# Where attention's value products stand in a slot, and from which queues three kinds of tiles are loaded

**Profiler page.** One profiled execution on the slowest core, in us unless ns is written; L12 is line 12 of the kernel. 1 busy time (PEld: TensorE's weight loads), 2 busy tenths in 40 slices (PEclk: granted clock), 3 DMA queues, 4 the chain that ended last, 5 costly groups with the idle time before them and its releaser, 6 DMA issues.

```text
span 2373.9 us, 49325 instructions; the slowest of 8 cores (2360.2 to 2373.9 us)
## 1 busy us (share of the span) xinstructions
PE 2256.3 (95%) x15770; PEld 1288.3 (54%) x15770; DVE 1420.3 (60%) x2951; ACT 1081.8 (46%) x1650; POOL 985.4 (42%) x1579
## 2 busy tenths in 40 slices
PE   6889999999979999999999998996999999999998
PEld 2445555555546777777777774443444444444443
DVE  1367777777765455555555547775777445654462
ACT  3356666666674333333333335563555323442241
POOL 1133222332225566566656534543434334443433
PEclk9999999999988999999999999998999999999999
DMA  9977667775566365655643363999351322233112
GB/s 257 212 169 167 165 157 183 176 170 139 138 201 196 95 149 136 146 134 126 156 120 100 92 200 71 122 111 131 69 126 53 113 79 71 79 113 114 54 61 97
DMA packets 283485, 311.65 MB, mean 131 GB/s; under 512 B 108560, under 2 KB 231456, under 8 KB 281632
## 3 DMA queue, kind: packets, MB, share of 16 engines
q1 hardware_dynamic: 260768, 272.30, 42.5%
q0 software_dynamic: 22464, 36.18, 11.4%
HBM read 244.65 MB, written 112.47 MB: 150 GB/s over the span
## 4 chain that ended last, share of the span: by engine, by line
PE 83%; DMA 6%; DVE 4%; issue 3%; ACT 2%; SPq 2%; POOL 1%; DVEq 0%; ACTq 0%; POOLq 0%
PE psum_all L2102 24%; PE psum_all L2133 13%; PE psum_all L962 9%; PE psum_all L1663 9%; PE psum_all L1676 5%; PE psum_all L1726 5%; PE psum_all L1685 5%; PE psum_all L954 4%; PE psum_all L1672 2%; DMA t_h2b<-hx2T 2%; DMA t_wa<-w_ada 2%; DMA t_war<-w_ada 1%; PE psum_all L1044 1%; DVE t_hx L1132 1%; DVE t_rtmp L1193 1%
## 5 line engine op out<-in xcount | busy, mean ns | idle before, releaser
L2102 PE MATMUL psum_all<-t_h2b,t_wu 128*128 128x512 bf16 x2816 | 612.5, 380 | 18.0 <-DMA t_h2b<-hx2T 18.0
L2102 PEld LDWEIGHTS psum_all<-t_h2b,t_wu 128*128 128x128 bf16 x2816 | 276.0, 98 | 351.9 <-issue 22.1
L2154 ACT ACTIVATE t_ct<-psum_all,t_cv 128x512 f32<-128x512 f32 x352 | 271.4, 776 | 254.0 <-PE psum_all L2102 248.9
L2200 DVE SCALAR_TENSOR_TENSOR t_ct<-psum_all,t_cv,t_ct 128x512 f32<-128x512 f32 x352 | 260.1, 747 | 137.3 <-ACT t_ct L2154 137.3
L2207 DVE SCALAR_TENSOR_TENSOR t_ct<-psum_all,t_cv,t_ct 128x512 f32<-128x512 f32 x352 | 246.5, 743 | 0.0
L1663 PE MATMUL psum_all<-t_hx,t_wg 128*128 128x256 bf16 x1792 | 213.9, 273 | 0.0
L1783 ACT ACTIVATE t_th<-psum_all 128x512 f32<-128x512 f32 x128 | 76.4, 597 | 295.7 <-PE psum_all L1663 295.7
L962 PE MATMUL psum_all<-t_w1r,t_hx 128*128 128x512 bf16 x816 | 192.4, 380 | 10.2 <-DVE t_rtmp L1193 7.7
L1883 DVE SCALAR_TENSOR_TENSOR t_m<-t_th,psum_all 128x512 f32<-128x512 f32 x128 | 87.9, 687 | 167.7 <-PE psum_all L1676 167.5
L1663 PEld LDWEIGHTS psum_all<-t_hx,t_wg 128*128 128x128 bf16 x1792 | 174.1, 98 | 25.6
L790 ACT ACTIVATE t_PT<-t_T 128x512 bf16<-128x512 f32 (+1 forms) x192 | 114.9, 612 | 104.5 <-DVE t_T L1216 100.9
(11 more groups left out here) (192 smaller groups left out, 3810.1 us busy)
## 6 DMA issues: line engine op xcount, KB each, us to landing
t_xt<-x SPq DMA_DIRECT2D x61, 512.0 KB, 6.1
t_war<-w_ada SPq DMA_DIRECT2D x128, 128.0 KB, 3.7
x<-t_x SPq DMA_DIRECT2D x32, 512.0 KB, 6.1
t_h2b<-hx2T SPq DMA_DIRECT2D x16, 1024.0 KB, 11.7
t_x1b<-x SPq DMA_DIRECT2D x32, 512.0 KB, 4.4
y<-t_x SPq DMA_DIRECT2D x32, 512.0 KB, 2.9
t_hTlo<-hT_lo SPq DMA_DIRECT2D x8, 1408.0 KB, 10.5
hT_lo<-t_hTA SPq DMA_DIRECT2D x6, 1408.0 KB, 23.6
```

The costliest lines, as they stand in the source:

```text
L2102: i = w.e.matmul(banks[RB[(N2 + u) % 6]][:, 0:FB], wu[:, k, part * 1408 + fp * 128:part * 1408 + (fp + 1) * 128], h2b_r[q % 2][:, k, :], s ...
L2154: w.e.activation(ct_all[:, F % 3, part, 0:FB], banks[RB[(N2 + u) % 6]][:, 0:FB], AF.Identity, scale=cw[:, fch, 2:3], bias=cbias[:, fch:fch ...
L2200: w.e.scalar_tensor_tensor(ct[:, 1:FB + 1], pu[:, 0:FB], cw[:, fch, 1:2], ct[:, 1:FB + 1], ALU.mult, ALU.add).then_inc(S5["v_c1"].sem, 1)
```

**Starting point.**

- median of 3 runs (lowest to highest): 2383.45 us (2380.01 to 2384.67)
- the profiled execution: its time, its span: 2375.41 us, 2373.9 us
- TensorE matmuls busy (L2102, the up projection, alone): 2256.3 us, 95% of the span (612.5 us)
- VectorE, ScalarE, GpSimd busy: 1420.3, 1081.8, 985.4 us
- h2b block loads: number, size, median time from issue to landing: 16, 1024.0 KB, 11.7 us
- two loads of h2b issued right behind hidden-block stores: at 1590.17 and 1627.33 us
- those stores (L2045): issued at: 1589.62 and 1626.77 us
- hidden-block stores: size, median time to landing: 1408.0 KB, 23.6 us
- pieces of w_ada: number, size, median time to landing: 128, 128.0 KB, 3.7 us

**Task.**

```python
sh1, sc1, g1, sh2, sc2, g2 = jnp.split(c_silu @ w_ada[l] + b_ada[l], 6, axis=-1)
hx = _modulate(_rmsnorm(x, norm1_g[l]), sh1, sc1)
...
(xq, xk, xv, xrq, xrk, xrv, xrg, xga, xgb) = jnp.split(hx @ w_in[l], IN_OFFSETS, axis=-1)
...
o_na = _na_latent(grid(xq), grid(xk), grid(xv), kc_na, vc_na, na_rpb[l])   # 8 x 16 neighbourhood + context keys
...
o_ret_x, _, _ = _bi_retention(q_r, k_r, _heads(xrv, RET_HEADS), ret_log_decay_fwd[l], ret_log_decay_bwd[l], s_f, s_b)
o_ret = _ret_output(o_ret_x, xrg)
x = x + g1 * _merge(o_na, o_ret, xga, xgb, w_proj_na[l], w_proj_ret[l], w_out[l])
hx2 = _modulate(_rmsnorm(x, norm2_g[l]), sh2, sc2)
x = x + g2 * _conv_ffn(hx2, w_up[l], conv_w[l], conv_b[l], w_down[l])
...
return _rmsnorm(x, final_norm_g)
```

**Modification.** In each slot of the attention part the value product of the slot's pair stands right behind the projection group, ahead of the transposes and state products, and no longer last. The loads of x tiles from the eighth on and of the `w_ada` pieces are issued by ScalarE and no longer by SyncE. The loads of `h2b` blocks after the first are issued by ScalarE, ahead of the second pair of the block before, and GpSimd issues its eight weight loads of the feed-forward part at pairs 12, 18, ..., 54 and no longer at 12, 17, ..., 47. The functions `sp1_x`, `sp1_war` and `sp5_load` have the same bodies under the names `x_load`, `act1_war` and `h2b_load`.

```diff
@@ -694,15 +694,9 @@
             w.wait_ge(S1["a_sf"], k - 2)
             w.e.dma_start(out=sf_d[k - 3, :, :], in_=Sfb[:, :]).then_inc(S1["sf_st"].sem, 16)
 
-    def sp1_war(w, n):
-        q, k = ad_ops[n]
-        w.wait_ge(S0["v_ad"], n - 2)
-        w.e.dma_start(out=war[:, n % 3, :], in_=w_ada_d[k * 128:(k + 1) * 128, 2048 + q * 256:2304 + q * 256]
-                      ).then_inc(war_ld[n % 3].sem, 16)
-
...
@@ -728,12 +722,6 @@
                 w.wait_ge(S0["v_gc"], 18)
                 w.e.dma_start(out=gbc_d[:, :].rearrange("o (i p) -> (o i) p", p=128), in_=aacc[0:16, 0:128]
                               ).then_inc(S0["gbc_st"].sem, 16)
-            m = x_at.get(s + 1, 0)
-            if 5 <= m < 32:
-                sp1_x(w, m + 2)
-            if s == 42:
-                for n in range(3):
-                    sp1_war(w, n)
             if s == 18:
                 w.wait_ge(S0["row_v"], 2)
                 w.wait_ge(S0["row_a"], 2)
@@ -760,10 +748,6 @@
                 sp1_oT(w, o_at[s - 2] // 4)
             if s - 2 in s_at and s_at[s - 2] % 2 == 1:
                 sp1_sf(w, s_at[s - 2] // 2)
-            for n in ad_slot.get(s - 1, ()):
-                if n + 3 < 128:
-                    sp1_war(w, n + 3)
-
 
     def act1_sq(w, m):
         w.wait_ge(x_ld[xt_of[m]], 16 * x_nth(m))
...
@@ -861,6 +845,12 @@
         if i == 14:
             act2_cast(w, 2)
 
+    def act1_war(w, n):
+        q, k = ad_ops[n]
+        w.wait_ge(S0["v_ad"], n - 2)
+        w.e.dma_start(out=war[:, n % 3, :], in_=w_ada_d[k * 128:(k + 1) * 128, 2048 + q * 256:2304 + q * 256]
+                      ).then_inc(war_ld[n % 3].sem, 16)
+
     def act1(w):
         for s in range(NSLOT):
             if s + 1 in pair_at:
@@ -877,14 +867,24 @@
                 act1_sf(w, s_at[s - 1] // 2)
             if s < 2:
                 act1_xn(w, s + 4)
+                if s == 1:
+                    x_load(w, 7)
             if s + 1 in x_at and x_at[s + 1] >= 6:
                 act1_xn(w, x_at[s + 1])
+                if x_at[s + 1] < 32:
+                    x_load(w, x_at[s + 1] + 2)
             if s == 0:
                 act1_sq(w, 5)
             if s + 4 in x_at and x_at[s + 4] < 11:
                 act1_sq(w, x_at[s + 4])
             if s + 7 in x_at and x_at[s + 7] >= 11:
                 act1_sq(w, x_at[s + 7])
+            if s == 42:
+                for n in range(3):
+                    act1_war(w, n)
+            for n in ad_slot.get(s - 1, ()):
+                if n + 3 < 128:
+                    act1_war(w, n + 3)
             if 0 <= s - TAB < 4:
                 act2_tab(w, s - TAB)
             if s >= NS:
...
@@ -1087,6 +1087,8 @@
                 pe1_S(w, pair_at[s + 1])
             if s < NS:
                 pe1_group(w, s)
+            if s in pair_at:
+                pe1_PV(w, pair_at[s])
             if s in x_at:
                 pe1_xT(w, x_at[s])
             if s in q_at:
@@ -1101,9 +1103,6 @@
                 pe1_gt(w)
             if s >= NS:
                 pe1_join(w, s - NS)
-            if s in pair_at:
-                pe1_PV(w, pair_at[s])
-
 
     def hx_dst(m, k):
         B, c0 = blk(m)
...
@@ -2073,8 +2072,6 @@
 
     def sp5(w):
         for q in range(NQ):
-            if q + 1 < NQ:
-                sp5_load(w, q + 1)
             g = q - NB5
             if q < NB5:
                 sp5_hst(w, q)
...
@@ -2179,6 +2176,8 @@
     def act5(w):
         for q in range(NQ):
             for F in range(11 * q, 11 * q + 11):
+                if F % 11 == 1 and q + 1 < NQ:
+                    h2b_load(w, q + 1)
                 act5_c0(w, F)
                 if F % 11 > 0:
                     act5_si(w, F - 1)
...
@@ -2333,8 +2332,8 @@
             pool5_h(w, F)
             if F < 4:
                 pool5_drain(w, F)
-            if 12 <= F < 52 and F % 5 == 2:
-                pool5_wu(w, F // 5 - 2)
+            if 12 <= F < 60 and F % 6 == 0:
+                pool5_wu(w, F // 6 - 2)
             q = F // 11
             if F % 11 == 10 and q > NB5:
```

More of the change, by code:

```diff
@@ L426, in sp0 @@
         for m in range(3):
-            sp1_x(w, m)
+            x_load(w, m)
         for n in range(4):
@@ L625, in x_pre, with x_load @@
         return max((n for n in range(m) if xt_of[n] == xt_of[m]), default=-1)
-    def sp1_x(w, m):
+    def x_load(w, m):
         t = x_tiles[m]
@@ L1578, in sp2 @@
                 w.wait_ge(S2["p_g"], 8 * 14)
-                sp5_load(w, 0)
+                h2b_load(w, 0)
     def pe2_free(w, it):
@@ L2028, in fch_of, with h2b_load @@
         return part * 22 + (F // 88) * 11 + F % 11
-    def sp5_load(w, q):
+    def h2b_load(w, q):
         t0 = blk5(q) * FB
```

**After the run.** Run time went down by 0.54%.

| | before | after |
|---|---|---|
| times on this chip | 2380.01 to 2384.67 us | 2367.95, 2370.07, 2372.74 us |
| ratio after to before, 95% interval | | 0.9946 [0.9928, 0.9964] |
| profiled execution: its time, its span | 2375.41, 2373.9 us | 2367.95, 2366.4 us |
| TensorE matmuls busy | 2256.3 us (95%) | 2263.8 us (96%) |
| first up-projection matmul, mean of 8 cores | 1412.5 us | 1417.5 us |

Three of the six executions of the changed kernel, and one of the six of the kernel before (2407.42 us), had one die at a lower granted clock; all comparisons here leave such executions out. The kernel became 0.54% faster, 12.9 us of 2383.8.

What follows compares the result with a forecast made beforehand. The prediction took TensorE, busy for 95% of the span, to bound the kernel. It summed 15 (feed-forward) + 3 (value products) - 1 (issues) = 17 us, from 2383 to 2366 us, range 2350 to 2384 us.

Steps and rivals of the forecast that it cites:

- The main cause: Feed-forward part: an h2 block load behind the 1408 KB store in SyncE's queue landed in 49.6 us; TensorE waited 18.0 us.
- The spreading of the weight loads: Feed-forward part: weight loads go from every fifth to every sixth step, named beside the queue move; no separate size given.
- The term for the feed-forward part: Feed-forward part: the place where TensorE waits for the h2 block costs about 20 us, of which 15 us are won.
- a later block that waits "a little" for its load: Feed-forward part: DMA engines stay full for the same bytes, so a later block may wait; 15 of 20 us counted.
- The term for the value products: Attention part: value products placed earlier give transposes and state products one or two microseconds more for inputs; 3 us won.
- The cost of the issues: Attention part: about 155 issues of 0.5 us on ScalarE, some 78 us over 600, hidden; perhaps 1 us lost.
- The way to the slower side: Attention part: full-queue issues hold ScalarE, later transposes delay bias sums; TensorE loses 30 us, 2396 us; slower by over 0.2%: 0.12.

**Why the prediction was mostly right, and where it missed.**

The forecast was 2366 us, a gain of 17 us, with 2350 to 2384 us as the range; measured was a gain of 12.9 us (ratio 0.9946 [0.9928, 0.9964]).

**The main cause was the one forecast.** Before the change, one load of a 1024 KB block of h2 stood in SyncE's queue directly behind a 1408 KB store of hidden tiles, while GpSimd's queue moved the down-projection weights. It took 42.4 to 51.8 us to land, and TensorE waited 10.9 to 20.2 us for it, once on each core, with a lower granted clock during the wait and just behind it (0.83 in the mean of 60 us on core 4). With the h2b loads alone moved to ScalarE's queue that wait was gone on all 8 cores and the up projection took 857.8 us from first to last matmul, as after the whole change, instead of 869.2 before and 865.4 and 864.2 in two kernels on that run's own chip with this part untouched; its one time was 2362.39 us, 7.8 us below the mean of the kernel before on that chip. With the load merely issued ahead of the store, in the same SyncE queue, it landed in 6.5 us in the mean instead of 45.9, and the kernel took 2358.4 and 2359.0 us where the one before took 2375.5 to 2379.4. Part of that is that it then starts 6 us earlier, before the down weights do; but the load of the next block, which falls in the middle of them in every kernel, took 20.0 us ahead of its store and 33.4 to 42.3 us behind it (means of 8 cores in four kernels; 37.7 us in the one where only the store stood ahead of it). It is the place behind the store that made the load late, with the down weights stretching the time of both.

The Trainium skill states the mechanism in "DMA: Bandwidth & Descriptors", section "Queues, rings and completion order": each DMA engine takes one ring's descriptors in order and goes round between the rings that have work. By that rule a load behind a store in one ring waits for the store, and one in another ring shares the engines with it; the traces agree, for that next load with 33.4 to 42.3 us behind the store, 27.5 us in a ring of its own beside it, and 20.0 us ahead of it.

**The spreading of the weight loads got credit that it had not earned.** The forecast named it beside the queue. With the weight loads alone at every sixth step the kernel took 0.9997 [0.9967, 1.0027] of the time before: the late load was now the next one, 40.5 us on core 4, and TensorE waited 0.6 to 9.3 us for it, 5.3 in the mean, where it had been 9.4 to 14.3.

**The term for the feed-forward part, 15 of 20 us, was mis-sized by 4 us.** The late load was worth more than the 15: at the 126th of ScalarE's 352 evacuations of the up projection, behind the hole, the part was 16.3 us ahead of before (mean of 8 cores). But 4.9 us of it were lost again by the 192nd, at one place: GpSimd waits there for the last store of hidden tiles, 12.4 to 15.6 us where it was 6.8 to 12.2 before, and TensorE behind it for 1.7 to 4.8 us. The part won 11.4 us. The forecast had taken 5 us off for a later block that waits "a little" for its load; the wait that came was another, behind the last store. Why the store lands later is not settled. It is not just the h2b load that runs beside it from the other queue: with only the weight loads moved, and every load behind this store in the same queue, TensorE waited 0.5 to 5.1 us there as well, and with the loads ahead of the stores in SyncE's queue up to 2.2 us.

**The term for the value products, 3 us won, was the step that failed.** The reasoning was that transposes and state products, put behind the value products, would find their inputs ready. The waits that it named did not shrink (5.7 to 6.0 us for the normalised tile, 3.4 to 3.4 us for the bank, each on the slowest core; in the mean of 8 cores the first was 5.1 us before and 6.5 with the value products alone moved), which suggests that the pace of ScalarE and VectorE sets their length and not TensorE's order. The attention and retention parts together ended 5.0 us later after the change; of these some 2 already stood before the first projection group, which this part of the change does not touch. With the value products alone moved they ended 3.9 us later than in the trace of before, and 4.4 to 6.2 us later than in three kernels on the same chip without the move. The loss arose between the first and the last projection group, most of it in the slots with an x tile. There TensorE's recorded waits grew by 2.1 us (45.0 to 47.1, mean of six cores), and those for VectorE's evacuation of the keys, which frees the bank of a later group, by as much (2.8 to 4.8); how the rest of the loss came about stays open. The value products did begin to wait for the exponentials, 4.9 us where it was 0.4, but only behind the last group, where TensorE's waits as a whole fell from 15.2 to 13.8 us. With the value products put back in the changed kernel the ratio was 0.9945 [0.9927, 0.9963], so this loss is seen in the traces' starts but not resolved in the time.

**The cost of the issues, 1 us, was right in kind and even too dear.** With the x tiles and the pieces of w_ada alone moved to ScalarE's queue the kernel took 0.9988 [0.9974, 1.0001], and the up projection began 2.3 us earlier than in the trace of before (1.2 and 1.8 us earlier than in two other kernels on its chip), not later. An issue took 0.33 us in the median, not the 0.5 us reckoned with; the longest of the loads of `w_ada` took 1.8 us. The way to the slower side, ScalarE held up by an issue into a full queue, did not happen: in the attention part TensorE's waits did not grow by these issues, and no h2b issue from ScalarE took over 0.39 us on the core where one from SyncE had taken 8.7 us.

By the traces, 11.4 won and 5.0 lost leave 6.4 us in the mean of the cores, and 7.5 us on the slowest ones; the timed difference is 12.9 us. The profiled execution of before was 4.6 us faster than the fastest timed one, which is about the rest; what was longer in the timed ones no trace shows, but the late load alone differed between traces, with means of 14.3, 10.1 and 9.4 us of waiting in three kernels in which it was not touched (the last two on another chip than the result's). So the sizes above hold to a few us; that 15 + 3 - 1 = 17 us came close to the 12.9 measured is in part luck, since the 3 us had the wrong sign and the traces account for only half of the 12.9.

**What to carry to other kernels.**

When one DMA lands far over its median and an engine waits for it, look at what was issued just before it in the same queue: issuing the urgent load ahead of the bulky store, in the same queue, had no cost that the runs show and won 0.8% here (2358.4 and 2359.0 us against a mean of 2377.6), more than the whole change's 0.54%. Spreading the other traffic moved the hole here and halved it, without a gain in time. Giving an engine's inputs more time by reordering its program pays only if the wait named in the profile is a matter of order; here the two waits named stayed as they were, and the reordered slots took 3 to 5 us longer in all.

**What the runs showed that was not expected.**

- A load of 1024 KB in the middle of the down weights took 37.7 us with a 1408 KB store ahead of it in its queue, 42.3 us with the end of an earlier load ahead of it as well, and 20.0 us ahead of the store. That fits a queue in which all that stands ahead is paid for at the rate that GpSimd's weight loads leave: on core 4 of the kernel before the late load landed 15.1 us after the store ahead of it, and the mean DMA share of those 60 us was 1.21.
- The Trainium skill, "DMA: Bandwidth & Descriptors", section "Issuing engines are not separate DMA queues", says that issuing from several engines only saves the time that the issue takes. The runs do not contradict it. With the h2b loads moved to ScalarE's queue and nothing else changed, the late load's mean landing fell to 24.9 us from 41.0 to 45.9 us in three kernels that left it where it was; but it was then also issued ahead of the store, and ahead of the store in SyncE's own queue it landed in 6.5 us. No run has the load behind the store in time but in another queue, which alone would show what a queue of its own is worth.
- Loads behind the store also took long to issue: 4.6 to 10.3 us for the late one and the next in the kernel before, against 0.36 us ahead of the store in the same queue and 0.37 us from ScalarE's. What stands ahead is not the whole cause: with the loads of x and `w_ada` moved out of SyncE's queue the late load was issued behind the same store in 0.6 to 1.9 us, and still took 41.0 us to land.
